# Norm chunks ahead of a weight split, context squares inside the gate products, and rotary turnings one unit later

**Profile.** One profiled execution on the slowest core, in us unless ns is written; L12 is line 12 of the kernel. 1 busy time (PEld: TensorE's weight loads), 2 busy tenths in 40 slices (PEclk: granted clock), 3 DMA queues, 4 the chain that ended last, 5 costly groups with the idle time before them and its releaser, 6 DMA issues.

```text
span 2933.8 us, 45051 instructions
## 1 busy us (share of the span) xinstructions
PE 2829.1 (96%) x19106; PEld 2586.9 (88%) x19106; DVE 1769.3 (60%) x2683; ACT 1150.9 (39%) x1847; POOL 150.2 (5%) x117
## 2 busy tenths in 40 slices
PE   9998999999999899899999999999999999989999
PEld 8998999999999799888889868888888888877899
DVE  7777776776455677765554544655547743364654
ACT  4435444444455544432223353322224222245443
POOL 0000000000122101000001031000000000000000
PEclk9999999999999899999999999999999999999999
DMA  9654665767544266443443401434433542232452
GB/s 302 215 190 130 207 217 171 229 218 232 173 146 144 72 227 212 149 160 114 157 129 113 131 31 58 142 124 144 139 112 129 168 155 92 77 93 75 157 182 94
DMA packets 409422, 441.00 MB, mean 150 GB/s; under 512 B 20418, under 2 KB 370054, under 8 KB 409094
## 3 DMA queue, kind: packets, MB, share of 16 engines
q1 hardware_dynamic: 409078, 437.67, 46.5%
q10 hardware_dynamic: 144, 0.46, 0.0%
HBM read 433.11 MB, written 4.98 MB: 149 GB/s over the span
## 4 chain that ended last, share of the span: by engine, by line
PE 82%; DVE 4%; ACT 2%; POOL 1%; issue 1%; POOLq 0%; DVEq 0%; ACTq 0%
PE bank L270 81%; PE bank L281 1%; DVE lo L1530 1%; POOL tmp L2295 1%; DVE tmp L1646 0%; DVE in_lo L1657 0%; ACT in_hi L990 0%; ACT hi L931 0%; DVE tmp L1878 0%; DVE soft L2021 0%; POOL work L2282 0%; DVE tmp L1900 0%; DVE stat L1631 0%; DVE stat L1633 0%; DVE stat L1628 0%
## 5 line engine op out<-in xcount | busy, mean ns | idle before, releaser
L270 PE MATMUL bank<-in_hi,hi 128*128 128x256 f32 (+1 forms) x3760 | 1195.8, 318 | 53.4 <-DVE in_lo L1657 22.7
L270 PE MATMUL bank<-in_lo,hi 128*128 128x256 f32 (+1 forms) x3760 | 1186.0, 315 | 0.0
L270 PE MATMUL bank<-in_hi,lo 128*128 128x256 f32 (+1 forms) x3760 | 1185.8, 315 | 0.0
L1530 DVE TENSOR_TENSOR lo<-raw,hi 128x1024 fp32r<-128x1024 f32 (+4 forms) x712 | 797.6, 1164 | 361.5 <-ACT hi L931 360.9
L931 ACT ACTIVATE hi<-raw 128x1024 fp32r<-128x1024 f32 (+4 forms) x712 | 673.0, 995 | 597.9 <-PE bank L270 568.6
L270 PEld LDWEIGHTS bank<-in_hi,hi 128*128 128x128 f32 x3760 | 726.2, 193 | 107.3 <-issue 36.4
L270 PEld LDWEIGHTS bank<-in_hi,lo 128*128 128x128 f32 x3760 | 726.1, 193 | 42.4
L270 PEld LDWEIGHTS bank<-in_lo,hi 128*128 128x128 f32 x3760 | 726.7, 193 | 41.3
L270 PE MATMUL bank<-h_hi,hi 128*128 128x256 f32 (+1 forms) x1608 | 502.0, 312 | 2.2 <-DVE h_lo L1951 2.1
L270 PE MATMUL bank<-h_hi,lo 128*128 128x256 f32 (+1 forms) x1608 | 499.1, 310 | 0.0
L270 PE MATMUL bank<-h_lo,hi 128*128 128x256 f32 (+1 forms) x1608 | 498.9, 310 | 0.0
(11 more groups left out here) (154 smaller groups left out, 1800.8 us busy)
## 6 DMA issues: line engine op xcount, KB each, us to landing
raw<-in_ffn_w_up SPq DMA_DIRECT2D x88, 1024.0 KB, 5.4
raw<-in_ffn_w_gate SPq DMA_DIRECT2D x87, 1024.0 KB, 5.4
raw<-in_ada_w SPq DMA_DIRECT2D x72, 1024.0 KB, 5.2
raw<-in_ffn_w_down SPq DMA_DIRECT2D x64, 1024.0 KB, 5.0
raw<-in_attn_w_qkv SPq DMA_DIRECT2D x36, 1024.0 KB, 5.0
raw<-in_ffn_w_down SPq DMA_DIRECT2D x20, 768.0 KB, 4.3
raw<-in_ab_w_in SPq DMA_DIRECT2D x8, 1024.0 KB, 5.5
raw<-in_ffn_w_down SPq DMA_DIRECT2D x15, 512.0 KB, 3.5
```

Of the source, the lines that this page charges most:

```text
L270: done = self.q.e.matmul(out, lhs, rhs, start=start, stop=stop)
L1530: self.q.e.tensor_tensor(lo[:, part], raw[:, part], hi[:, part].bitcast(F32), ALU.subtract).then_inc(*self.mark("lo_split", ("lo_half", j, ...
```

**Old kernel.**

| what | value |
|---|---|
| time, median of 3 runs | 2935.76 us (2933.73 to 2937.37) |
| the profiled execution's own time | 2935.6 us |
| its span | 2933.8 us, mean granted clock 0.984 |
| TensorE (PE) busy | 2829.1 us, 96% |
| VectorE (DVE) busy | 1769.3 us, 60% |
| ScalarE (ACT) busy | 1150.9 us, 39% |
| granted clock, 1604 to 1632 us | 0.94 |
| granted clock, 1819 to 1847 us | 1.00 |
| granted clock, 2200 to 2228 us | 0.94 |
| granted clock, 2580 to 2600 us | 0.91 |
| granted clock, 2600 to 2642 us | 0.92 |

**Task.**

```python
def rmsnorm(x, g):
    xf = x.astype(jnp.float32)
    y = xf * lax.rsqrt(jnp.mean(xf * xf, axis=-1, keepdims=True) + EPS)
    return (y * g.astype(jnp.float32)).astype(x.dtype)

def half_ffn(x, shift, scale, gate, g, w_gate, w_up, w_down):
    h = rmsnorm(x, g) * (1 + scale) + shift
    return x + 0.5 * gate * swiglu(h, w_gate, w_up, w_down)

def apply_axial_rope(x, cos, sin):
    xf = x.astype(jnp.float32)
    a, b, cc, d = jnp.split(xf, 4, axis=-1)
    rot = jnp.concatenate([-b, a, -d, cc], axis=-1)
    return (xf * cos + rot * sin).astype(x.dtype)

# mla_mixer, project(hh):
        z = hh @ w_in
        c_q = rmsnorm(z[..., :MLA_Q_RANK], g_q)
        c_kv = rmsnorm(z[..., MLA_Q_RANK:MLA_Q_RANK + MLA_KV_RANK], g_kv)
        k_rope = z[..., MLA_Q_RANK + MLA_KV_RANK:]
        q = (c_q @ w_uq).reshape(bb, nn, MLA_HEADS, MLA_NOPE + MLA_ROPE)
        k_nope = (c_kv @ w_uk).reshape(bb, nn, MLA_HEADS, MLA_NOPE)
...
    qr_l = apply_axial_rope(qr_l, cos[:, None, :], sin[:, None, :])
    kr_l = apply_axial_rope(kr_l, cos, sin)
```

**Change tried.** Three orders of work change; no operation is added or dropped.

1. In `norm_tail`, ScalarE and VectorE make the latents' chunks 3 and 4 ahead of the split in `take`, not behind it. In `norm_start`, VectorE makes chunks 5, 6 and 7 together ahead of the splits; before, 7 came behind them and the variance of the context.
2. In layer 3, ScalarE squares the context's chunks inside the gate products (at `f0 == 16`), not in the first part of the down products; GpSimd sums them as they come.
3. In the latent attention, TensorE's small products for the key's rotary part come behind the first `uq` unit, and the turning of each `uq` unit comes behind the next unit; the last comes behind the second head of `uk`.

```diff
--- before.py
+++ after.py
@@ -784,12 +784,18 @@
         self.project(("mla_kr",), w_in[:, 512:576], 64, xk, n)
         self.latent_sum("kv", 7680 + 3 * S, 1, n)
 
-        self.q.wait_ge(*self.at("rope"))
-        self.q.wait_ge(*self.at("free", ("mla_kr", 0)))
-        ps = self.bank("kr")
-        self.mm(ps[:, 0:n], b["dup"], b["kr"][0:ROPE, :], True, True, ("full", ("kr",)))
-        ps = self.bank("kr_turned")
-        self.mm(ps[:, 0:S], b["dup_rotate"], b["kr"][0:ROPE, 0:S], True, True, ("full", ("kr_turned",)))
+        def key_rope():
+            self.q.wait_ge(*self.at("rope"))
+            self.q.wait_ge(*self.at("free", ("mla_kr", 0)))
+            ps = self.bank("kr")
+            self.mm(ps[:, 0:n], b["dup"], b["kr"][0:ROPE, :], True, True, ("full", ("kr",)))
+            ps = self.bank("kr_turned")
+            self.mm(ps[:, 0:S], b["dup_rotate"], b["kr"][0:ROPE, 0:S], True, True, ("full", ("kr_turned",)))
+
+        def rotate(j):
+            self.q.wait_ge(*self.at("free", ("uq", j, 2)))
+            ps = self.bank("rotated", j)
+            self.mm(ps[:, 0:S], b["rotate"], b["spare"][:, 0:S], True, True, ("full", ("rotated", j)))
 
         w_uq = a["mla_w_uq_2"][0].rearrange("(k p) n -> p k n", p=P)
         for c in range(3):
@@ -806,9 +812,10 @@
                     w = [t[:, c, part * P:(part + 1) * P] for t in (hi, lo)]
                     self.mm3(ps[:, 0:S], w, (b["cq_hi"][:, c, :], b["cq_lo"][:, c, :]), c == 0, c == 2,
                              *(events if c == 2 else ()))
-            self.q.wait_ge(*self.at("free", ("uq", j, 2)))
-            ps = self.bank("rotated", j)
-            self.mm(ps[:, 0:S], b["rotate"], b["spare"][:, 0:S], True, True, ("full", ("rotated", j)))
+            if j:
+                rotate(j - 1)
+            else:
+                key_rope()
         unit, hi, lo = self.take(a["mla_w_uk_2"][0].rearrange("(k p) n -> p k n", p=P))
         self.q.wait_ge(*self.at("latent_lo", "kv", 0))
         for h in range(MLA_HEADS):
@@ -816,6 +823,8 @@
             w = [t[:, 0, h * P:(h + 1) * P] for t in (hi, lo)]
             events = [("full", ("uk", h))] + ([("used", unit)] if h == MLA_HEADS - 1 else [])
             self.mm3(ps[:, 0:n], w, (b["ckv_hi"], b["ckv_lo"]), True, True, *events)
+            if h == 1:
+                rotate(MLA_HEADS // 2 - 1)
         att = self.k.mla_attention()
         def scores(item, banks, events):
             pair, t = item
@@ -944,8 +953,8 @@
         self.rms_chunks(name, layer, shift, 0, (0, 1, 2))
         for d in (d0, d0 + 1):
             residual(d, 1)
+        self.rms_chunks(name, layer, shift, 0, (3, 4))
         self.take()
-        self.rms_chunks(name, layer, shift, 0, (3, 4))
         for _ in range(late):
             self.take()
         for d in (d0 + 2, d0 + 3):
@@ -1096,6 +1105,9 @@
                     done += 1
                 if i == 0 and f0 == 4:
                     self.transpose_in("ctx", 1)
+                elif i == 3 and f0 == 16:
+                    for d in range(DC):
+                        self.feed_norm("ctx", d, (1,))
             self.stat_free = [("h", i, last - 1)]
             if last == FC:
                 self.q.e.preload_act_table_set("natural_log_exp_and_others")
@@ -1104,8 +1116,8 @@
             for d0 in range(0, DC - 4 if by_stream else DC, 2):
                 for f0, f1 in parts:
                     self.take()
-                    if i == 3 and d0 == 0:
-                        self.context_norm(parts.index((f0, f1)))
+                    if i == 3 and d0 == 0 and f1 == last:
+                        self.context_norm()
                 layer = out_norm[0:2] == "ln"
                 for d in (d0, d0 + 1):
                     self.residual([("x", i, g, d, s) for s in streams],
@@ -1119,15 +1131,11 @@
                 self.h_free = [("full", ("down", i, g, DC - 1, 1))]
         self.chunk_free = {}
 
-    def context_norm(self, part):
-        if part == 0:
-            for d in range(DC):
-                self.feed_norm("ctx", d, (1,))
-        elif part == 2:
-            self.chunk_free = {}
-            self.root("ctx", 1, S)
-            self.rms_chunks("r40", 0, 0, 1, range(DC))
-            self.stat_free = self.tmp_free = [("in", "r40", DC - 1, 1)]
+    def context_norm(self):
+        self.chunk_free = {}
+        self.root("ctx", 1, S)
+        self.rms_chunks("r40", 0, 0, 1, range(DC))
+        self.stat_free = self.tmp_free = [("in", "r40", DC - 1, 1)]
 
     def first_products(self):
         self.take(2)
@@ -1580,8 +1588,8 @@
         self.rms_chunks(name, name, layer, shift, 0, (0, 1, 2))
         add(d0, 1)
         add(d0 + 1, 1)
+        self.rms_chunks(name, name, layer, shift, 0, (3, 4))
         self.take()
-        self.rms_chunks(name, name, layer, shift, 0, (3, 4))
         add(d0 + 2, 1)
         add(d0 + 3, 1)
         self.in_late = chunk_free[1] if chunk_free else self.in_free
@@ -1591,12 +1599,11 @@
 
         name, layer, i, shift, scale = self.norming
         self.norming = None
-        self.rms_chunks(name, name, layer, shift, 0, (5, 6))
+        self.rms_chunks(name, name, layer, shift, 0, (5, 6, 7))
         for _ in range(self.late):
             self.take()
         self.take(SPLIT_SLOTS - 1)
         self.variance(name, 1, ("mean", name, 1), 1.0, RMS_EPS, S)
-        self.rms_chunks(name, name, layer, shift, 0, (7,))
         self.newton(name, 1, S)
         for _ in range(early):
             self.take(SPLIT_SLOTS - 1)
@@ -1844,13 +1851,12 @@
                                                                  (s,), out_norm), 1)
                 self.h_free = [("full", ("down", i, g, DC - 1, 1))]
 
-    def context_norm(self, part):
-        if part == 2:
-            self.rms_gain("ctx", 0, 0, 1)
-            self.variance("ctx", 1, ("mean", "ctx", 1), 1.0, RMS_EPS, S)
-            self.newton("ctx", 1, S)
-            self.rms_chunks("r40", "ctx", 0, 0, 1, range(DC))
-            self.stat_free = self.tmp_free = []
+    def context_norm(self):
+        self.rms_gain("ctx", 0, 0, 1)
+        self.variance("ctx", 1, ("mean", "ctx", 1), 1.0, RMS_EPS, S)
+        self.newton("ctx", 1, S)
+        self.rms_chunks("r40", "ctx", 0, 0, 1, range(DC))
+        self.stat_free = self.tmp_free = []
 
     def first_products(self):
         self.take(2)
```

**After the run.** New time over old: 0.9919, so faster.

The changed kernel takes 2910.8 us (median of four runs, 2910.2 to 2915.04) against 2935.62 us: a ratio of 0.9919 with a 95% interval of 0.9901 to 0.9936, so it is faster by 24.8 us. The spans of the profiled executions are 2933.8 and 2909.6 us.

What follows compares the result with a forecast made beforehand. TensorE, busy 96% of the span, was taken as the bound. Stage ends 10.7, context's sum 3.4 and latent attention about 4 us sum to 18.1 us; with 1 us for the clock, the forecast was 2916.5 us, range 2909 to 2927.

Steps and rivals of the forecast that it cites:

- the stage ends: Four ends of stages with spread norms, near 1605, 1820, 2200, 2580 us: 2.9 + 2.9 + 2.3 and 2.6 of 4.9, 10.7 us.
- the context's sum: Near 1160 us: squares and GpSimd's additions begun in the gate products are long done, saving TensorE's 3.4 us wait.
- the clock: Granted clock dips around three waits and in the latent attention; fewer waits may give back some microseconds, 1 counted.
- Chunk 7 ahead of the split: Stage ends: chunk 7 waits behind a 2.35 us split on VectorE, TensorE starts 2.65 us late; chunks 5 to 7 go first.
- The delayed splits cost nothing: Stage ends: one split's unit is wanted only after chunk 7 and the mean; the earlier split's 1.7 us delay fits its slack.
- the strongest way to a slower kernel: Delayed splits hold TensorE 2.35 us at four stage ends for two units, losing 18.8 us: 2937 or 2942 us; slower 0.02.
- Chunks 3 and 4 ahead of the split: Stage ends: moving these chunks ahead of the earlier split delays it by about 1.7 us, within its slack.
- The turnings a unit later: Latent attention: other products fill waits of 1.8 us for the key copy and 3.6 us before turnings, about 4 us net.
- The wait behind the first turning: Latent attention: other products do not fill this wait, because the VectorE chain still sets the time there.

**Why the prediction was right, and which term was too small.**

The prediction said 2916.5 us, 19 us faster: TensorE is the bound, and the change takes its waits away. It became 24.8 us faster, 2910.8 us, inside the range given. The main cause is the one foretold: the waits that TensorE lost. A count of the n-th matmul in both traces gives 17.9 us for them, against 18.1 us in the prediction. That the two sums agree so closely is partly luck: the stage ends gave 1.6 us more than foretold, the context's sum 1.0 less and the latent attention 0.9 less. What was too small is the clock, which was counted at 1 us and gave about 7.5 in the first profiles of the two kernels and 6 in the second. With chunk 7, chunks 3 and 4, the squares or the turnings put back alone, the median time was longer by 10.9, 2.8, 4.8 and 5.6 us, together 24.0 of the 24.8.

- **Chunk 7 ahead of the split (foretold as the reason for the stage ends): shown.** With the low half of chunk 7 alone put back behind the weight splits on VectorE the kernel took 2921.7 us, 10.9 us more than the changed one, and TensorE waited 2.27 us near 2200 us behind a split of 2.35 us again. This one order on VectorE is the largest part of the gain.
- **The delayed splits cost nothing (foretold: within their slack): held.** Near 1605 and 2200 us the changed kernel has no wait of TensorE at all. Splits of 2.35 us in two units at four places, the strongest way to a slower kernel, would have shown there. (By the prediction's own terms that way leads to 2936.5 us, and to 2940.5 without the turnings' 4 us, where it says 2937 and 2942.)
- **Chunks 3 and 4 ahead of the split (counted only near 1820 us): a small step that was too narrow.** With these alone put back TensorE lost 1.04, 0.61, 1.07 and 0.60 us at the four stage ends, 3.3 us, in a kernel of 2913.6 us. All four stage ends together gave 12.3 us without the clock, against 10.7 foretold. Near 1820 us TensorE's wait for chunk 3 (1.27 us) went, but its wait for chunk 5 grew from 1.61 to 2.54 us: on VectorE that chunk still stands behind a split of 2.36 us and the last sums. What moving it ahead as well would give, no run shows.
- **The context's sum (foretold as 3.4 us, gained whole): the wait went, but a third of it came back.** TensorE gained 3.7 us and lost 1.2 again about 20 us later, where it now waits 1.0 us for VectorE's `ada` products (the weights of the norms' modulation times the conditioning vector). VectorE did not finish its chain there much earlier (the products end at 1183.9 instead of 1185.0 us), so TensorE ran into the next limit. With the squares alone put back into the down products the kernel took 2915.6 us, the wait of 3.4 us returned and that later wait vanished, which shows the cause. Net 2.4 us.
- **The turnings a unit later (foretold as 4 us net): about 3 us of waits.** With them alone put back the kernel took 2916.4 us and TensorE lost 5.8 us in the latent attention, of which two half-speed stretches make some 3. The wait behind the first turning stayed, as foretold, though it fell from 2.2 to 1.3 us: the copy that TensorE waits for starts only when the key's chain on VectorE is done.
- **The clock (counted as 1 us): this term failed.** Before, five stretches of 3.4 us at half clock followed waits in the places that the change touches; after, none, in two profiles. What one costs can be read where the same products ran with and without it: 5.05 against 3.55 us at the stage end near 1605 us in two profiles of the kernel before, and 5.17 against 3.67 us behind the context's sum. That is 1.5 us each, 7.5 us for five, and 6 us for the four of its second profile. The profile of the kernel before had shown them, with a granted clock of 0.94, 0.94, 0.91 and 0.92 where TensorE waited, and 0.09 of a 20 us stretch is 1.8 us; the sum should have had these, at least for the waits that it took away. When the turnings alone were put back, their waits came back and two half-speed stretches with them.

The Trainium skill, "TensorE: Matmul & The Clock Gate", section "Terms", estimates the penalty of throttled time as that time multiplied by the share of clock pulses held back. For 3.4 us at half clock that would be an estimate of 1.7 us; the runs here show 1.4 to 1.5, a little less, and agree in kind.

One thing stays open: why a wait of the same length has a half-speed stretch behind it in one execution and not in another. The 2.5 us wait that is left near 1820 us had one in the kernels with squares or turnings put back, and none in two profiles of the changed kernel, with the same products. The wait of 1.0 us for the `ada` products had one in the kernel with chunks 3 and 4 put back, and none in the changed kernel. So the clock's share of the gain varies from execution to execution: the times of the kernel before spread over 4.5 us, from 2932.9 to 2937.4, as much as three such stretches would make.

**What to carry to other kernels.**

When one engine runs its list in order, put what the busiest engine needs next ahead of long work that it needs later, and check the slack of what is moved back; here 0.5 us of work stood behind a split of 2.35 us, at four places, and TensorE waited 2.0 to 2.7 us at each. When adding up the waits that a change removes, add what the clock loses behind them, read from the granted clock of the stretch. And follow the chain that fed a removed wait a little further: if the feeding engine does not finish earlier, part of the gain is lost at the next point where the two meet.

**What was not expected of the hardware.**

TensorE's granted clock fell to half for 3.4 us behind waits of 1.0 to 3.4 us, and such a stretch cost 1.4 to 1.5 us where the same products ran with and without it. It did so for some of equal waits and not for others, from execution to execution: the kernel before and the changed kernel had five and none between 1600 and 2640 us in their first profiles, three and none in their second.
